# Wide norms: the two halves of the squares' total are added on VectorE before one product with ones

### Which function is being tuned?

```python
def rms_norm(x, gain):
    xf = x.astype(jnp.float32)
    y = xf * lax.rsqrt(jnp.mean(xf * xf, axis=-1, keepdims=True) + NORM_EPS)
    return (y * gain.astype(jnp.float32)).astype(x.dtype)
...
    x = x + merged @ w_out[l]
    x = x + conv_ffn(rms_norm(x, norm_ffn_g[l]), ffn_w_up[l], ffn_conv_w[l], ffn_conv_b[l],
                     ffn_w_down[l])
```

### What does the change do?

The last of the three additions of a wide norm is followed by a fourth, which adds the second half of `total` to the first half, with a semaphore of its own (`folded`). TensorE waits for that semaphore and multiplies the ones with the 256 folded columns in one product. This holds for eight of the nine wide norms; the norm `last` has another path and stays as it is.

```diff
-        sq_six = sem("sq_six")
+        sq_six, folded = sem("sq_six"), sem("folded")
...
-                pe.wait_ge(sq_added, 3 * n["totals"])
-                product(sums_bank(name)[:, 0:S], [(C("ones"), total[:, c * S:(c + 1) * S]) for c in range(2)])\
-                    .then_inc(s_done, 1)
+                pe.wait_ge(folded, n["totals"])
+                mm(sums_bank(name)[:, 0:S], C("ones"), total[:, 0:S], start=True, stop=True).then_inc(s_done, 1)
...
                 V.tensor_tensor(total[:, :], sqr[:, 0:2 * S] if i == 1 else total[:, :],
                                 sqr[:, 0:2 * S] if i == 2 else sqr[:, 2 * S:4 * S], ALU.add).then_inc(sq_added, 1)
+                if i == 3:
+                    dve.wait_ge(sq_added, k + 1)
+                    V.tensor_tensor(total[:, 0:S], total[:, 0:S], total[:, S:2 * S], ALU.add).then_inc(folded, 1)
```

### What did one profiled run look like?

One profiled execution on the slowest core, in us unless ns is written; L12 is line 12 of the kernel. 1 busy time (PEld: TensorE's weight loads), 2 busy tenths in 40 slices (PEclk: granted clock), 3 DMA queues, 4 the chain that ended last, 5 costly groups with the idle time before them and its releaser, 6 DMA issues.

```text
span 1174.4 us, 21776 instructions
## 1 busy us (share of the span) xinstructions
PE 1152.0 (98%) x8784; PEld 1082.2 (92%) x8784; DVE 778.9 (66%) x1227; ACT 599.5 (51%) x946; POOL 103.6 (9%) x112
## 2 busy tenths in 40 slices
PE   8999999999999999999998999999999999999997
PEld 8986788889999999999996999999999879999997
DVE  6864587665767799995664577775655446777653
ACT  6663555653465666654432444435567645444453
POOL 0010122004530033330000000000000000000000
PEclk9999999999999999999998999999999999999999
DMA  9332333333434555535641555535653115455451
GB/s 354 133 142 99 153 108 126 109 108 126 181 143 146 183 195 194 194 128 183 230 140 63 189 196 192 184 124 189 226 180 109 72 72 215 179 182 180 144 187 62
DMA packets 30077, 185.54 MB, mean 158 GB/s; under 512 B 3472, under 2 KB 3728, under 8 KB 13104
## 3 DMA queue, kind: packets, MB, share of 16 engines
q1 hardware_dynamic: 29424, 183.40, 44.0%
q10 hardware_dynamic: 576, 1.05, 0.3%
HBM read 183.39 MB, written 1.05 MB: 157 GB/s over the span
## 4 chain that ended last, share of the span: by engine, by line
PE 90%; DVE 6%; ACT 3%; issue 1%; DMA 1%; SPq 0%; DVEq 0%; ACTq 0%
PE bank L852 71%; PE bank L900 6%; DVE w_lo L1734 2%; PE bank L909 1%; PE O L1230 1%; PE S L1132 1%; ACT w_hi L1323 1%; PE T L1203 1%; PE bank L934 1%; ACT pr L1559 1%; PE S L833 1%; PE bank L944 1%; PE S L1260 1%; PE bank L833 1%; DMA x<-x_in 1%
## 5 line engine op out<-in xcount | busy, mean ns | idle before, releaser
L1323 ACT ACTIVATE w_hi<-ring 128x1024 fp32r<-128x1024 f32 (+2 forms) x348 | 316.3, 957 | 338.9 <-PE bank L852 338.7
L1734 DVE TENSOR_TENSOR w_lo<-ring,w_hi 128x1024 fp32r<-128x1024 f32 (+2 forms) x348 | 370.4, 1106 | 154.3 <-ACT w_hi L1323 153.0
L852 PE MATMUL bank<-xh,w_hi 128*128 128x256 f32 x1600 | 454.1, 284 | 0.3 <-DVE w_lo L1734 0.3
L852 PE MATMUL bank<-xh,w_lo 128*128 128x256 f32 x1600 | 449.1, 281 | 0.0
L852 PE MATMUL bank<-xl,w_hi 128*128 128x256 f32 x1600 | 449.0, 281 | 0.0
L852 PEld LDWEIGHTS bank<-xh,w_hi 128*128 128x128 f32 x1600 | 301.7, 189 | 2.8 <-issue 1.8
L852 PEld LDWEIGHTS bank<-xl,w_hi 128*128 128x128 f32 x1600 | 301.8, 189 | 0.2
L852 PEld LDWEIGHTS bank<-xh,w_lo 128*128 128x128 f32 x1600 | 301.5, 188 | 0.0
L852 PE MATMUL bank<-hid_hi,w_hi 128*128 128x256 f32 x528 | 148.4, 281 | 0.6 <-DVE w_lo L1734 0.6
L852 PE MATMUL bank<-hid_lo,w_hi 128*128 128x256 f32 x528 | 148.3, 281 | 0.0
L852 PE MATMUL bank<-hid_hi,w_lo 128*128 128x256 f32 x528 | 148.3, 281 | 0.0
(11 more groups left out here) (301 smaller groups left out, 1671.1 us busy)
## 6 DMA issues: line engine op xcount, KB each, us to landing
ring<-w_up SPq DMA_DIRECT2D x22, 1024.0 KB, 4.7
ring<-w_upa SPq DMA_DIRECT2D x22, 1024.0 KB, 4.8
ring<-w_upb SPq DMA_DIRECT2D x22, 1024.0 KB, 4.8
ring<-w_gate SPq DMA_DIRECT2D x12, 1024.0 KB, 4.9
ring<-w_down SPq DMA_DIRECT2D x16, 704.0 KB, 4.0
ring<-w_downa SPq DMA_DIRECT2D x16, 704.0 KB, 4.1
ring<-w_downb SPq DMA_DIRECT2D x16, 704.0 KB, 4.1
ring<-w_xbc SPq DMA_DIRECT2D x6, 1024.0 KB, 4.8
```

The lines of the kernel that those rows point to most:

```text
L852: last = mm(out, lhs, rhs, start=(start and k == 0 and (a, b) == (0, 0)), **kw, stop=(whole and k == ks[-1] and (a, b) == (1, 0)))
L1323: A(w_hi[:, q % 2, a:e], raw[:, a:e], ACT.Copy).then_inc(hi_ready, 1)
L1734: last = V.tensor_tensor(w_lo[:, q % 2, a:e], raw[:, a:e], w_hi[:, q % 2, a:e], ALU.subtract)
```

### How long did it take before?

| | before |
|---|---|
| median of 3 runs | 1173.43 us (1172.96 to 1176.35) |
| profiled execution, its time | 1176.22 us |
| profiled execution, span | 1174.4 us |
| granted TensorE clock, share of full | 0.994 |
| PE busy | 1152.0 us (98%) |
| DVE busy | 778.9 us (66%) |
| ACT busy | 599.5 us (51%) |
| chain that ended last | PE 90%, DVE 6%, ACT 3% |
| additions of squares (L1976) | 26, 685 ns median each |
| moved from HBM | 183.39 MB, 157 GB/s |

### What happened to the run time?

The kernel needs nearly the same time, 0.36% less.

| | before | after |
|---|---|---|
| median, first measurement (12 executions each) | 1173.58 us | 1169.40 us (1166.57 to 1174.25) |
| ratio to before, 95% interval | | 0.9964 (0.9947 to 0.9981) |
| median, measured again (6 executions) | 1173.82 us (23 executions) | 1166.71 us (1166.12 to 1172.50) |
| ratio to before, 95% interval | | 0.9946 (0.9931 to 0.9960) |
| profiled execution, span | 1174.4 us | 1164.9 us |

The change makes the kernel faster by 4 to 7 us, where 1.7 us were forecast (1173.43 to 1171.7). The 18 executions after the change lie in two groups, ten from 1166.1 to 1168.3 us and eight from 1170.5 to 1174.3; of the kernel before none of the 35 executions in the table took less than 1171.4.

A forecast was written before the change was run, and what follows sets the result against it. The prediction took TensorE to bound the kernel (1152.0 us busy of 1174.4). Terms -2.15 - 0.3 + 0.45 = -2.0 us took 1173.43 to 1171.4, plus 0.3 for later waits: 1171.7 us, between 1169.5 and 1174.2.

The forecast's parts named there:

- ffna and ffnb: Two norms where TensorE goes straight from a group into the product; the fold fits in, each gives 0.43 us.
- x1: Norm where TensorE goes straight into the product and the add ended at least 0.9 us before: 0.43 us saved.
- mem, mixb: Norm where TensorE goes straight from a group into the product; the fold fits in, 0.43 us saved.
- ssm: Norm where TensorE waits for the add; the fold replaces the dropped product, 0.45 against 0.43 us: nothing gained.
- ffn1: Norm where the fold pushes back the next weights' low parts, on the chain of waits: 0.45 us lost.
- mixa: Norm where the low parts behind the fold end near 594.15, TensorE there about 594.23: 0.3 us saved.
- the five norms where TensorE goes straight into it: x1, mem, ffna, mixb and ffnb: add ended at least 0.9 us before the product, 2.15 us saved in all.
- The added 0.3 us for later waits: Added to 1171.4 us for later waits that take some of the saving back, giving 1171.7.
- The way to the other side: Low parts behind the fold late at most of eight norms, 8 x 0.45 us lost: 1177.0 us; slower had chance 0.07.

### Why was the prediction wrong?

The forecast was 1171.7 us within 1169.5 to 1174.2, and a chance of 0.12 for faster by over 0.3%. Measured were 1169.4 us (ratio 0.9964, 0.9947 to 0.9981) and, again, 1166.7 (0.9946). The first lies 0.1 us below the range, the second 2.8.

**The main cause.** The gain comes mostly from the long dense stretches of TensorE behind the norms ffna and ffnb, whose matmuls were not edited. With a product of two ahead of them they ran at 118.7 ns for one matmul or slower in six stretches of six; with one, at 117.3 ns in seven of eight. Over 1,584 and 1,536 matmuls this is 4.1 us. With the change at these two norms alone the kernel had 0.9975 (0.9960 to 0.9989) of the time before; with a third matmul added to their products, which is more work, it had 0.9970 (0.9959 to 0.9981).

**The step that failed.** The prediction put the two norms at the 0.43 us each of the dropped matmul and the matmuls behind them at nothing, and added up: "The sum is -2.15 - 0.3 + 0.45 = -2.0 us, which TensorE, bound nearly to the end, should keep." It took for granted that dense matmuls cost the same whatever stands ahead of them; the runs showed 4.1 us there, twice the whole forecast gain. The dense stretch (187.97 us for 1584 matmuls, 118.7 ns for one) is in the chain of the kernel before, but no other piece of the same work was held beside it: there other groups of 48 matmuls take 5.63 and 5.75 us in the chain, 117.3 and 119.8 ns for one, at a granted clock of 1.00.

**The terms at the norms.** What the change did at each norm, from the start of the last matmul ahead of the product to that of the second matmul behind it, or at mem of the first (behind a product the start of the first matmul is recorded as little as 28 ns after that of the product's last, so the second is the safer mark):

| norm | forecast, us | the two traces, us |
|---|---|---|
| x1 | -0.43 | -0.26 |
| mem | -0.43 | -0.43 |
| ssm | 0 | +0.03 |
| ffn1 | +0.45 | +0.30 |
| mixa | -0.3 | -0.27 |
| ffna, ffnb | -0.43 each | -0.43 each |
| mixb | -0.43 | +0.32 |
| sum | -2.0 | -1.2 |

- That a dropped matmul gives 0.43 us where TensorE doesn't wait was right to 0.01 us at mem, ffna and ffnb.
- At x1 only 0.26 us came. The prediction had the add end at least 0.9 us before the product at the five norms where TensorE goes straight into it; at x1 it ended 0.67 us before (18.86 and 19.53 us). With the fold behind it, which ended at 19.48, the shorter product began at 19.54, 0.07 us later than the pace of the matmuls ahead would have had it.
- That the fold takes the place of the dropped matmul at ssm was right: both are 0.43 us in the chain.
- That the fold is paid at ffn1 was right; the size was 0.3 instead of 0.45, since 0.34 us pass from the start of the fold to the next operation of VectorE, and the low parts had 0.05 us to spare.
- That the late low parts at mixa take back a part was right: 0.27 us saved for a forecast of 0.3.
- mixb was wrong in sign. VectorE runs there from `xn2l` through the add, `w_lo` and `xl` without a pause, and TensorE needs `xl` for the group behind the product. Before the change TensorE already waited for it: `xl` was ready 0.09 us before TensorE went on, 0.97 us behind the start of the product instead of 0.67 as at ffna. So a shorter product alone gains nothing there (0.02 us with one product and no fold), and the fold is paid. The prediction looked at when the add ended and not at what came behind it.

These misses take 0.8 us from the gain and alone would have left the forecast in its range. The added 0.3 us for later waits had the right sign and was too small.

**The way to the other side,** that the low parts are late at most of the eight norms, didn't happen. VectorE's work behind the fold came late at ffn1 and, for `xl`, at mixb, 0.6 us together, and took back a part at mixa. With the fold alone, and the product of two kept, the kernel took 1.0004 (0.9995 to 1.0014) of the time before.

**What stays open.** At ffna and ffnb one or three matmuls in the product brought 117.3 ns in nine stretches of ten and two in none of six, and a pace once begun held for over 1,500 matmuls. What in TensorE holds it was not found. The number of matmuls is not all of it, either. The one stretch of eight that fell to 120.0 ns behind a single matmul is also the only one of them with a group of 48 matmuls at 118.7 ns ahead of the product (5.70 us); ahead of the seven others it took 5.63 us, 117.3 ns. In the kernel with one product and no fold the single product of mixa, with matmuls at 118.7 ns ahead of it, was again followed by 120.0 ns (5.76 us for 48). And at mixa a product of two was followed by 117.3 ns in two profiles of five (5.63 us in the repeat of the kernel before, 5.64 with the fold alone). So the pace ahead of the product seems to count too; no run changed it alone. The stretch behind ffn1, which starts by a wait for VectorE and not by the product, had 117.3 ns in four of eight profiles and 118.7 in the other four, without a pattern by kernel. The gain of 4 to 7 us hence hangs on how many executions fall to which pace; a change that shifts the start of these stretches may lose it again.

### What carries over to other kernels?

Where TensorE runs thousands of matmuls without a wait, work out length by count for each stretch before and after and in a repeated profile: 1% of pace over 3,000 matmuls was worth 4.1 us, over three times the 1.2 us that the edited instructions saved. Test such a gain with a variant that does more work ahead of the stretch, since a gain that survives it isn't due to the work removed. And put an added operation to the account of everything that its engine does next in one go, not only of what it feeds.

### What did the runs show of the hardware?

- Unbroken streams of float32r matmuls (128 x 128 weights, 256 columns, a new load of weights for each) ran at one of three steady paces, 117.3, 118.7 or 120.0 ns, at a granted clock of 1.00. Within the slowest every interval is 120 ns; the two others repeat intervals of 115 to 120 and of 115 to 122 ns. The Trainium skill (TensorE: Matmul & The Clock Gate, section Back-to-back issue gap) gives 262 cycles for an isolated matmul of 256 columns, an estimate of 109 ns at 2.4 GHz from its table, and says that the loads of weights and the matmuls set the spacing together. All three paces here are above that figure, and the measured ones decide.
- Executions of one kernel differ by these paces: the stretch of 1,536 matmuls of the kernel after took 180.23 us in one profile and 184.32 in the other, 4.1 of the 5.8 us by which the two executions differ.
- After TensorE's wait for the pooling the granted clock fell to 1.2 GHz for a time that differed from execution to execution of the same kernel. From the start of the first of three groups of matmuls behind that wait to the start of the third it was 12.57 us in one profile of the kernel before and 10.26 in the other. In the profile with the fold alone the clock stayed at 1.00 there (615 to 630 us).
